# A third of the expert weight transfers issued by ScalarE on a DMA queue of its own

## What was changed

ScalarE issues units 8 to 15 of the next pair, in four transfers, on its own DMA queue. Each stands in its program behind the evacuation of an output bank, which waits for the same count of finished units as the transfer did on SyncE. SyncE issues the other 8 of the 12 transfers of a pair. ScalarE's loop over pairs becomes a loop over turns of two pairs, since the slots alternate. The first pair's units 8 to 15 still come from SyncE. Sizes, addresses, slots and the ring are as they were.

```diff
+SCALAR_UNITS = range(8, 16)
...
-            load_turns(main, moe_in, 0)
+            def own(first, end):
+                return [j for j in range(first, end, TWO) if j % PAIR_UNITS not in SCALAR_UNITS]
+
+            with nc.sync.Fori(0, TURNS - 1) as ii:
+                load_turn(main, moe_in, 0, ii, own(RING, TURN + RING))
+            load_turn(main, moe_in, 0, TURNS - 1, own(RING, TURN - RING))
...
-                load_end(main, moe_in, 0)
+                load_turn(main, moe_in, 0, TURNS - 1, own(TURN - RING, TURN))
...
-            def experts(s, i):
+            def experts(s, i, par=None):
...
                 for c in range(4):
                     act.wait_ge(s["unit"], CREDIT + PAIR_UNITS * i + 16 + 2 * c + 2)
                     nc.scalar.activation(y[:, c * 512:(c + 1) * 512], ps[:, 4 + c, :], ACT.Copy).then_inc(s["y"], 1)
-
-            with nc.scalar.Fori(0, PAIRS - 1) as i:
-                experts(main, i)
+                    if par is not None:
+                        u = SCALAR_UNITS[2 * c]
+                        slot = (PAIR_UNITS * (par + 1) + u) % RING
+                        act.dma_start(slots(slot, TWO), moe_source(i + 1, u)).then_inc(moe_in[slot], 16)
+
+            with nc.scalar.Fori(0, TURNS - 1) as ii:
+                experts(main, ii * 2, 0)
+                experts(main, ii * 2 + 1, 1)
+            experts(main, PAIRS - 2, 0)
```

## What the kernel has to compute

```python
t = rms_norm(h, g_ffn)                     # (256, 2048)
# combine: (256, 32), two experts of one group per token, zero elsewhere
out = 0
for e in range(32):
    hid = silu(t @ w1[e]) * (t @ w3[e])    # w1, w3: 2048 x 512
    out = out + combine[:, e:e + 1] * (hid @ w2[e])   # w2: 512 x 2048
h = h + out
```

## Baseline

| | |
|---|---|
| time, median of 3 runs | 1540.77 us (1540.65 to 1541.75) |
| the profiled execution | 1540.94 us, of which the span is 1539.2 us |
| granted TensorE clock, mean | 0.997 |
| busy share of the span | PE 98%, DVE 23%, ACT 13% |
| expert transfers | 192 of 2 MB, all issued from SyncE's queue |
| queue q1 | 492.85 MB, 78.4% of 16 engines' span |
| chain that ended last | PE 89%, DMA 9% |

### Profiler output for the unedited kernel

One profiled execution on the slowest core, in us unless ns is written; L12 is line 12 of the kernel. 1 busy time (PEld: TensorE's weight loads), 2 busy tenths in 40 slices (PEclk: granted clock), 3 DMA queues, 4 the chain that ended last, 5 costly groups with the idle time before them and its releaser, 6 DMA issues.

```text
span 1539.2 us, 20031 instructions
## 1 busy us (share of the span) xinstructions
PE 1509.6 (98%) x8466; PEld 895.3 (58%) x8466; DVE 359.3 (23%) x672; ACT 194.3 (13%) x363; POOL 13.9 (1%) x27
## 2 busy tenths in 40 slices
PE   8999999999999999999999999899999999998998
PEld 3444588886444756656655655656556655554443
DVE  0006244105403120120221221120120120120774
ACT  1101111100003110110111011010110110100210
POOL 0001100000000000000000000000000000000000
PEclk9999999999999999999999999999999999999999
DMA  9724533545335899999999999999999999999730
GB/s 393 255 69 134 188 123 124 198 164 188 141 137 217 349 427 428 429 428 428 428 429 428 428 428 429 426 427 427 429 428 429 428 428 429 427 425 426 282 137 34
DMA packets 46520, 499.07 MB, mean 324 GB/s; under 512 B 5096, under 2 KB 7304, under 8 KB 15240
## 3 DMA queue, kind: packets, MB, share of 16 engines
q1 hardware_dynamic: 43488, 492.85, 78.4%
q10 hardware_dynamic: 2984, 5.52, 1.2%
HBM read 494.68 MB, written 3.67 MB: 324 GB/s over the span
## 4 chain that ended last, share of the span: by engine, by line
PE 89%; DMA 9%; DVE 1%; issue 1%; ACT 0%; ACTq 0%; SPq 0%; DVEq 0%
PE ps L1395 23%; PE ps L1416 14%; PE ps L1218 11%; PE ps L1231 11%; PE ps L1349 8%; PE ps L1271 7%; PE ps L1488 6%; PE ps L1377 6%; DMA xa<-in_moe 4%; DMA ring<-in_moe 4%; PE ps L1141 1%; PE ps L1092 0%; PE ps L1405 0%; PE ps L1157 0%; PE ps L1333 0%
## 5 line engine op out<-in xcount | busy, mean ns | idle before, releaser
L1395 PE MATMUL ps<-ring,xa 128*64 128x256 f32 x3584 | 395.8, 381 | 4.8 <-DMA ring<-in_moe 4.8
L1395 PEld LDWEIGHTS ps<-ring,xa 128*64 128x64 f32 x3584 | 261.2, 138 | 133.6 <-DMA ring<-in_moe 7.5
L1416 PE MATMUL ps<-ring,work 128*64 128x512 f32 x896 | 196.2, 594 | 1.5 <-DMA ring<-in_moe 1.0
L1231 PE MATMUL ps<-xa,ring 128*128 128x256 f32 x768 | 171.7, 379 | 0.0
L1218 PE MATMUL ps<-ring,xa 128*128 128x512 f32 x384 | 168.9, 601 | 1.1 <-ACT xa L497 1.1
L1231 PEld LDWEIGHTS ps<-xa,ring 128*128 128x128 f32 x768 | 143.1, 190 | 18.6
L992 DVE TENSOR_TENSOR h<-ps,h 128x512 f32<-128x512 f32 x128 | 88.5, 692 | 248.2 <-PE ps L1377 248.2
L1416 PEld LDWEIGHTS ps<-ring,work 128*64 128x64 f32 x896 | 63.1, 137 | 122.5 <-issue 118.1
L1218 PEld LDWEIGHTS ps<-ring,xa 128*128 128x128 f32 x384 | 73.5, 193 | 92.7 <-issue 92.7
L1349 PE MATMUL ps<-work,xn 128*128 128x128 f32 x1024 | 120.9, 276 | 0.0
L1349 PEld LDWEIGHTS ps<-work,xn 128*128 128x128 f32 x1024 | 116.8, 192 | 6.2 <-issue 6.2
(11 more groups left out here) (207 smaller groups left out, 744.4 us busy)
## 6 DMA issues: line engine op xcount, KB each, us to landing
ring<-in_moe SPq DMA_DIRECT2D x168, 2048.0 KB, 24.6
xa<-in_moe SPq DMA_DIRECT2D x24, 2048.0 KB, 27.4
ring<-in_w_in SPq DMA_DIRECT2D x32, 768.0 KB, 4.3
ring<-in_w_in SPq DMA_DIRECT2D x16, 1024.0 KB, 14.1
ring<-in_wo SPq DMA_DIRECT2D x16, 1024.0 KB, 4.8
ring<-in_gate SPq DMA_DIRECT2D x16, 1024.0 KB, 18.9
ring<-in_w_in SPq DMA_DIRECT2D x16, 512.0 KB, 3.8
xa<-in_xT SPq DMA_DIRECT2D x4, 512.0 KB, 8.5
```

Of the source, the lines that this page charges most:

```text
L1231: m = nc.tensor.matmul(ps[:, b, j % 2 * S:(j % 2 + 1) * S], w[:, tok * 512 + j * P:tok * 512 + (j + 1) * P], xT[:, k, :], start=(k == 0 an ...
L1395: m = nc.tensor.matmul(ps[SLOTS * half:SLOTS * (half + 1), 2 + 2 * e + w, 0:SUB], xg[:, k, SLOTS * e:SLOTS * (e + 1)], rows[:, kk, SUB * h ...
L1416: m = nc.tensor.matmul(ps[SLOTS * e:SLOTS * (e + 1), 4 + c, :], hidT[:, e, k % 2, SLOTS * (k // 2):SLOTS * (k // 2 + 1)], rows[e][:, k, :] ...
```

## On the chip

New time over old: 1.0045, so close to no change.

The changed kernel took 1548.15 us (median of 5 runs, 1546.85 to 1549.77) against 1541.75 us of before on the same chip (1540.65 to 1542.15): ratio 1.0045, 95% interval 1.003 to 1.0059. It is 6.4 us slower. The profiled span grew by 8.1 us, from 1539.2 to 1547.3 us.

A forecast was written before the change was run, and what follows sets the result against it. The prediction took the full DMA engines, at 428 GB/s, to bound the experts. It added 10 us of TensorE lag to 1540.8 us for 1551 us, range 1538 to 1564, with slower at 0.67.

The forecast's parts named there:

- bound by the DMA engines: Expert stage: the DMA engines are full at 428 GB/s, 58.8 us per pair against TensorE's 56.7 us; no byte is removed.
- A rival of the prediction: Expert transfers: two queues feed the engines better, 435 instead of 428 GB/s, giving 1530 us; a faster kernel had chance 0.13.
- the last expert transfer would land when it did: End of the expert stage: engines remain full, so the last transfer lands near 1423 us, as before.
- the two queues would be served side by side, evenly: Expert transfers: each queue runs at half rate while ScalarE's lasts, 9.8 us per transfer; service in issue order gives 1541 us.
- 39 us: From the start of the w2 products: the time that ScalarE's four transfers occupy, at 9.8 us per transfer.
- the place of the stalls: Units 0 to 7 of the next pair: nearly in time with three transfers outstanding, stalls of some 10 us with four.
- the number of outstanding transfers would settle near four: Expert queue: a stalled TensorE frees no slots, so the queue stays near four instead of growing beyond six.
- The lag: End of the experts: TensorE about 2.5 transfers further back, 12 us; part may be caught up, 10 us enter the sum.
- TensorE waited already before the change at the end of the stage: Last pair: TensorE was already waiting for data, 30.07 us from issue to landing, so the added lag shows in the end.
- ScalarE's later issue: ScalarE's transfers: issued about 0.6 us later than SyncE's would be, costing nothing with so many outstanding.

## Review

### Why the direction was right, and which steps missed

The main cause of the 6.4 us: weights land out of the order in which TensorE reads them. The expert stage is bound by the DMA engines, which are full at 428 GB/s with or without the change. ScalarE's four transfers (units 8 to 15 of the next pair) share the engines with what SyncE has queued, so part of what lands is not what TensorE needs next. Before the change none of the 192 expert transfers was overtaken by a younger one; with it 36 were. At the same place of the same pair, where TensorE gets units 14 and 15, it is 7.6 us later than before, while the engines moved at the same rate: 7.6 us x 428 GB/s = 3.25 MB, or 1.55 transfers of 2.1 MB, had gone into younger transfers, of which one, units 16 and 17, had landed whole and lay unused. The last transfer lands at the same time as before (1422.98 and 1423.41 us), but TensorE still has more to work through behind it: the w2 products of the last pair end 8.2 us later, against a span that grew by 8.1 us. In waits, TensorE's matmuls stood 14.1 us for transfers instead of 7.4 us, and the 32 matmuls behind the last wait took 5.38 instead of 3.67 us, at a granted clock that had fallen to 0.50.

The runs exclude the rivals. With every transfer after the first 8 issued by ScalarE in the order of use, and its first issue in time, the kernel took 1540.63 us against 1540.86 us, so neither the issues nor ScalarE's longer program cost time. With each transfer cut into two units of 1 MB, one on each queue in the order of use, it took 1555.84 us, and 1555.45 us with both on one queue: the second queue by itself costs nothing, the smaller transfers cost 1%. None of these three let a transfer be overtaken by a younger one. What costs time is two queues that hold different stretches of the order. With ScalarE's third spread out as every third transfer 89 of 192 were overtaken and the kernel was slower still, 1553.54 us. Its last transfer also landed 3.1 us later than before, because of a late first issue; ScalarE's transfers landed after 14.7 us and SyncE's, issued around them, after 27.4 us.

Point by point:

- That the experts are bound by the DMA engines, and that the change would leave their rate alone, held: 428 GB/s in both. A rival of the prediction had 435 GB/s from better feeding, and 1530 us; no window showed it. The Trainium skill, "DMA: Bandwidth & Descriptors", in "Issuing engines are not separate DMA queues", says that transfers issued by several engines run on the same 16 DMA engines and interleave; the trace agrees, with 71.5% and 29.2% for the two queues in one stretch and no GB/s gained.
- That the last expert transfer would land when it did, near 1423 us, held: 1422.98 us.
- That the two queues would be served side by side, evenly, and not in order of issue held. From 1200 to 1210 us, with both queues backlogged, 50% of the bytes were ScalarE's. The Trainium skill, "DMA: Bandwidth & Descriptors", in "Queues, rings and completion order", says that each DMA engine goes round between the queues that have work, a packet at a time; the measured 50% agrees with the even split that this gives. The prediction gave ScalarE's four transfers 39 us; from their first packet to their last it was 39.4 us (1193.90 to 1233.27 us).
- The step that missed is the place of the stalls. The prediction had them at units 4 to 7, SyncE's, held up behind ScalarE's four: with four of SyncE's outstanding, as was the case, stalls of some 10 us. They did not come; of the 14.1 us of waits only 1.0 us were for SyncE's transfers. Two of its terms were wrong there. It counted the 39 us from the start of the w2 products (1186.71 us), but ScalarE issued first 3.8 us after that, and its first packet ran another 3.4 us later; until then SyncE's queue had the whole rate. SyncE's four landed 4.7, 12.0, 21.8 and 31.6 us after that start. And it had TensorE need them after 18, 21, 25 and 28 us, while the durations of its own rows give 21.2 us (13.88 + 7.06 + 0.22), 24.6, 28.1 and 31.6 us; its figures hold only when they are counted from ScalarE's first issue. So units 6 and 7 came just in time.
- What the runs showed in its place: the stalls are at units 14 and 15, ScalarE's own last transfer, which the prediction did not follow. It landed 47.0 us after the start of the w2 products, where TensorE is ready for it after some 45.5 us. SyncE goes on to issue units 16 and beyond while ScalarE's four are on their way, and those take their share. When they were held back until units 12 and 13 had landed, units 14 and 15 were waited for no more, and the stalls moved to units 6 and 7, where the transfer took 43 us; the kernel then took 1550.34 us. So the mechanism of the prediction exists, but it stood second.
- That the number of outstanding transfers would settle near four held roughly: the mean from issue to landing late in the stage (1300 to 1400 us) is 24.6 us, which over 4.9 us is 5.0, where before it was 32.0 us, or 6.5.
- The lag was mis-sized: 2.5 transfers or 12 us, of which 10 us were to remain at the end. Measured are 1.55 transfers, 7.6 us, and 6.4 us in the medians. The time forecast, 1551 us, was near the 1548.15 us in part by luck, since it rests on stalls at transfers that were hardly waited for.
- That TensorE waited already before the change at the end of the stage, and that the lag therefore shows in the end, held: in the profiled runs 7.6 us at one of the later pairs had become 8.2 us. A slower clock has a part in this, with 1.7 us behind the last wait, which the prediction had at nothing.
- ScalarE's later issue (0.6 us in the prediction) is smaller still. The issue stands at 1190.52 us, 0.15 us after its evacuation began, and does not wait for the evacuation's end. From the end of TensorE's last w2 product to the issue behind it, it was 0.16 us on ScalarE (1200.64 to 1200.80 us) and 0.15 us on SyncE in the kernel before (1194.26 to 1194.41 us).

### What to carry to other kernels

Where the DMA engines are full and a ring feeds one consumer, a second queue adds nothing and takes the order away: keep one stream of weights on one queue, whichever engine issues it, or, if two queues must be used, cut each transfer between them so that both keep the order, at the price of the smaller transfers (1% here). Read the gain or loss from what has landed at a given place of the consumer, at equal GB/s, rather than from the DMA engines' busy share: from 520 us on every window of the expert stage says that they are full, before and after. And look at the first refill of a ring: with nothing queued, a first issue 3.1 us late cost 3.4 us in a stage that the engines bound.

### What the runs showed of the hardware beyond that

- Two queues, each writing 64 of the 128 partitions in pieces of 16 KB, moved 249 GB/s with the engines full, against 428 GB/s for transfers to all 128 partitions. The Trainium skill, "SBUF — State Buffer", in "Door 1: The DMA port swizzle", says that DMA bandwidth depends on how many of SBUF's 16 ports the partitions reach. As an estimate from that page, a transfer to one half, which reaches 8 ports, gets half the rate; here both halves were in flight at once, and the measured rate was still only 58% of 428. SyncE's halves landed after 61.5 us and ScalarE's after 39.9 us. Whether the two queues worked on the same engines and ports in turn was not tried.
- Transfers of 1 MB, 8 KB for each partition, instead of 2 MB, 16 KB for each partition, cost 428 - 422 = 6 GB/s with the engines full, on one queue and on two alike, and 15 us of this kernel. Which of the two it is, the smaller pieces or the number of transfers, was not tried.
- A short queue does not wait its turn in time: with one or two transfers on it, they landed after 14.7 us, beside 27.4 us on the longer one.
- A second queue joined in with a delay: in each of the 15 blocks of the changed kernel ScalarE's first packet ran 3.4 to 3.5 us after its issue, and in the block looked at closely the first queue had all of the rate until then.
- A wait of 2.1 us was followed by a granted clock of 0.50, and cost another 1.7 us in the 32 matmuls behind it. Waits of over 3 us cost 1.7 us each in the same way, in the kernel that held SyncE's younger transfers back.
